# Index products, a transpose, query spreading and five residual adds put in other places of a two-layer decoder step

### What does this kernel compute?

```python
s = einsum('bqhd,bsd->bqhs', qi, ki)                       # indexer, 4 heads of 64
score = einsum('bqhs,bqh->bqs', relu(s), wi) * IDX_SCALE   # causal, then top_k of 64 keys
o = sparse_attend(q, gather(k, idx), gather(v, idx), valid)
h = h + o @ w_attn_out                                     # layer 0
h = h + conv_ffn(rmsnorm(h))                               # w_up 1024 x 5632, w_down 2816 x 1024
h = h + (gelu(gate) * rglru(conv(x))) @ w_rec_out          # layer 1
h = h + conv_ffn(rmsnorm(h))
y = rmsnorm(h)
```

### What was edited?

Six places move; the same values are computed.

- At the start ScalarE scales the first half of x before it rounds weight unit 0, not after.
- The indexer's products stand whole after unit 4, ahead of unit 5; before, they stood inside unit 5 behind ten of its matmuls.
- The spreading of the sample queries moves from unit 15 into unit 14; three of the sample dot products on VectorE come one step later.
- The last turn of a head (v7, step 28) writes bank B, as all others do, and waits for `o_lo` of head 2 as they do; before, it wrote bank E after `so_done`.
- In the output rounds of layer 1 (k == 3) GpSimd, not VectorE, adds the residual of chunks 0 to 4.
- In the same rounds the weight splits and chunk splits stand in another order: `hi(r0 + DC)` after five chunks, not three, and `lo(r0 + DC)` after the residual of chunk 5, with `chunk_rest` of chunk 4 ahead of that residual.

```diff
+ADDED_BY_POOL = 5
...
-            hi(0)
             act.wait_ge(r0tok_done, 1)
             nc.scalar.activation(xtok[:, 0, :], xtok[:, 0, :], ACT.Copy, scale=r0tok[:, 0:1]).then_inc(xn0, 1)
+            hi(0)
...
-                bank = E if n == len(TURNS) - 1 else B
-                nc.scalar.copy(tok[:, :, h * P:(h + 1) * P], bank[:, TP:2 * TP]...)
+                nc.scalar.copy(tok[:, :, h * P:(h + 1) * P], B[:, TP:2 * TP]...)
...
-                if u == 15:
+                if u == 14:
                     for t in range(2):
                         act.wait_ge(q_turned, t + 1)
...
-                    if k == 3 and n == 2:
-                        hi(r0 + DC)
-                if k == 1:
-                    hi(r0 + DC)
+                hi(r0 + DC)
...
-                if 16 <= u < 19:
-                    sample_dots(u - 15)
+                if 17 <= u < 20:
+                    sample_dots(u - 16)
...
-                        dve.wait_ge(acc_read, before(u) + 1)
-                        v.tensor_tensor(hT[:, n, :], hT[:, n, :], y32[:, n % 4, :], ALU.add).then_inc(h_added, 1)
-
-                if k == 3:
-                    lo(r0 + SLOTS + 1)
-                    for n in range(DC - 3):
-                        residual(n)
-                        if n in (0, 1):
-                            lo(r0 + SLOTS + 2 + n)
-                        if n:
-                            chunk_rest(k, n - 1)
-                    lo(r0 + DC)
-                else:
-                    for n in range(DC - 3):
-                        residual(n)
+                        if n >= ADDED_BY_POOL:
+                            dve.wait_ge(acc_read, before(u) + 1)
+                            v.tensor_tensor(hT[:, n, :], hT[:, n, :], y32[:, n % 4, :], ALU.add).then_inc(h_added, 1)
+
+                for n in range(DC - 3):
+                    residual(n)
+                    if k == 3 and n < SLOTS - 1:
+                        lo(r0 + n + 5)
+                    if k == 1:
                         chunk_rest(k, n)
-                residual(DC - 3)
+                    elif n:
+                        chunk_rest(k, n - 1)
                 if k == 3:
                     chunk_rest(k, DC - 4)
-                else:
-                    lo(r0 + DC)
+                residual(DC - 3)
+                lo(r0 + DC)
...
-                last = n == len(TURNS) - 1
-                if last:
-                    pe.wait_ge(so_done, 1)
-                elif at > LG + 4:
+                if at > LG + 4:
                     pe.wait_ge(o_lo, lows(at - LG - 5))
...
-                    elif u == 5:
-                        between = lambda i: index_products() if i == 6 else None
...
-                        between = lambda i: turn_picked() if i == 6 else None
-                    elif u == 15:
-                        between = lambda i: spread_queries() if i == 4 else None
+                        between = lambda i: turn_picked() if i == 6 else spread_queries() if i == 8 else None
...
+                if u == 4:
+                    pe.wait_ge(x_kept, 6)
+                    pe.wait_ge(roped, 3)
...
-                    pe.wait_ge(kv_kept, len(TURNS))
...
             def add_squares(k):
                 for c in range(DC):
                     n = DC * (k - 1) + c
+                    if k == 3:
+                        for added in (0, 1) if c == 0 else (c + 1,):
+                            if added < ADDED_BY_POOL:
+                                pool.wait_ge(acc_read, before(U_ROUT) + added + 1)
+                                g.tensor_tensor(hT[:, added, :], hT[:, added, :], y32[:, added % 4, :], ALU.add).then_inc(h_added, 1)
```

More of the change, by code:

```diff
@@ L685, in keep_turned @@
                 tok = ktok if kind == "k" else vtok
-                bank = E if n == len(TURNS) - 1 else B
-                nc.scalar.copy(tok[:, :, h * P:(h + 1) * P], bank[:, TP:2 * TP].rearrange("p (t d) -> p t d", t=2)).then_inc(kv_kept, 1)
+                nc.scalar.copy(tok[:, :, h * P:(h + 1) * P], B[:, TP:2 * TP].rearrange("p (t d) -> p t d", t=2)).then_inc(kv_kept, 1)
             def swap_halves(u):
@@ L1587, in turn_token_major @@
                 src = kT[:, h, :] if kind == "k" else vT[:, h % 2, :]
-                bank = E if last else B
-                t_.transpose(bank[:, TP:TP + P], src[:, 0:P], ident)
-                t_.transpose(bank[:, TP + P:2 * TP], src[:, P:TP], ident).then_inc(kv_turned, 1)
+                t_.transpose(B[:, TP:TP + P], src[:, 0:P], ident)
+                t_.transpose(B[:, TP + P:2 * TP], src[:, P:TP], ident).then_inc(kv_turned, 1)
             def head_logits(h):
@@ L1645, in spread_queries @@
                     ins.then_inc(q_turned, 1)
[L1647 to L1665, removed]
             def late_scores():
@@ L1743, in _ @@
                     unit(u, aH, aL, between=between)
+                if u == 4:
+                    pe.wait_ge(x_kept, 6)
+                    pe.wait_ge(roped, 3)
+                    pe.wait_ge(wi_kept, 1)
+                    pe.wait_ge(cb_in, 16)
+                    for t in range(2):
+                        t_.transpose(E[:, 4 * t:4 * t + 4], wiT[:, t * P:(t + 1) * P], ident[0:IH, 0:IH])
+                        t_.transpose(E[:, 64 + ID * t:64 + ID * t + ID], kiT[0:ID, t * P:(t + 1) * P], ident[0:ID, 0:ID])
+                    t_.transpose(E[0:NS, 192:256], kiT[0:ID, TP:T], ident[0:ID, 0:ID])
+                    t_.matmul(E[0:32, 16:24], cb[0:IH, CB_REP:CB_REP + 32], wiT[:, TP:T], start=True, stop=True).then_inc(wi_turned, 1)
+                    pe.wait_ge(ki_twice, 1)
+                    for ih in range(IH):
+                        r = slice(ID * (ih % 2), ID * (ih % 2) + ID)
+                        t_.matmul(AB[:, ih % 2, (ih // 2) * TP:(ih // 2 + 1) * TP], qiT[r, ih // 2, P:TP], kiT[r, 0:TP],
+                                  start=True, stop=True)
+                    for ih in (0, 2):
+                        ins = t_.matmul(C[:, ih // 2 * P:ih // 2 * P + P], qiT[0:ID, ih // 2, 0:P], kiT[0:ID, 0:P], start=True, stop=True)
+                    ins.then_inc(idx_mm, 1)
                 if u == 6:
```

### Where does the old version spend its time?

One profiled execution on the slowest core, in us unless ns is written; L12 is line 12 of the kernel. 1 busy time (PEld: TensorE's weight loads), 2 busy tenths in 40 slices (PEclk: granted clock), 3 DMA queues, 4 the chain that ended last, 5 costly groups with the idle time before them and its releaser, 6 DMA issues.

```text
span 597.4 us, 12720 instructions
## 1 busy us (share of the span) xinstructions
PE 580.2 (97%) x5009; PEld 501.2 (84%) x5009; DVE 461.1 (77%) x927; ACT 368.6 (62%) x625; POOL 220.5 (37%) x216
## 2 busy tenths in 40 slices
PE   7999998999999999999999999998999999999995
PEld 6888787988888888888888888786888888888885
DVE  4799899556887877788668898799887778785542
ACT  6974566576675656565555788755756566664322
POOL 3242328723364545452000212224645544432220
PEclk9999999999999999999999999999999999999998
DMA  9949678319776667688997862064766666779602
GB/s 264 261 132 262 181 196 266 109 54 294 236 201 191 204 187 204 189 232 233 265 269 211 236 177 72 2 177 137 208 195 200 193 196 201 226 216 242 182 9 74
DMA packets 205421, 113.29 MB, mean 190 GB/s; under 512 B 5561, under 2 KB 202217, under 8 KB 205337
## 3 DMA queue, kind: packets, MB, share of 16 engines
q1 hardware_dynamic: 203169, 106.33, 62.8%
q0 software_dynamic: 1680, 5.79, 2.9%
q10 hardware_dynamic: 512, 0.35, 0.2%
HBM read 108.83 MB, written 3.86 MB: 189 GB/s over the span
## 4 chain that ended last, share of the span: by engine, by line
PE 75%; DVE 17%; ACT 4%; issue 2%; POOL 1%; ACTq 0%; DVEq 0%; POOLq 0%
PE acc L1519 22%; PE acc L1516 22%; PE acc L1513 22%; DVE w_lo L977 6%; ACT w_hi L592 1%; DVE area L1107 1%; PE misc L1869 1%; PE acc L1698 1%; DVE scratch L1057 1%; PE acc L1700 1%; PE acc L1699 1%; PE acc L1539 1%; DVE area L1058 1%; PE misc L1636 1%; DVE aL L986 1%
## 5 line engine op out<-in xcount | busy, mean ns | idle before, releaser
L1513 PE MATMUL acc<-aH,w_hi 128*128 128x264 f16 (+1 forms) x888 | 245.1, 276 | 2.3 <-DVE aL L986 1.4
L1516 PE MATMUL acc<-aL,w_hi 128*128 128x264 f16 (+1 forms) x888 | 245.1, 276 | 0.0
L1519 PE MATMUL acc<-aH,w_lo 128*128 128x264 f16 (+1 forms) x888 | 245.0, 276 | 0.0
L977 DVE SCALAR_TENSOR_TENSOR w_lo<-stage,w_hi 128x1024 f16<-128x1024 f32 (+1 forms) x155 | 206.3, 1337 | 27.6 <-ACT w_hi L592 27.4
L592 ACT ACTIVATE w_hi<-stage 128x1024 f16<-128x1024 f32 (+1 forms) x155 | 171.4, 1110 | 32.1 <-PE acc L1519 25.2
L1513 PE MATMUL acc<-zH,w_hi 128*128 128x264 f16 x384 | 106.0, 276 | 0.0
L1516 PE MATMUL acc<-zL,w_hi 128*128 128x264 f16 x384 | 106.0, 276 | 0.0
L1519 PE MATMUL acc<-zH,w_lo 128*128 128x264 f16 x384 | 106.0, 276 | 0.0
L1513 PEld LDWEIGHTS acc<-aH,w_hi 128*128 128x128 f16 (+1 forms) x888 | 87.0, 98 | 16.4 <-DVE aL L986 1.9
L1516 PEld LDWEIGHTS acc<-aL,w_hi 128*128 128x128 f16 (+1 forms) x888 | 88.3, 99 | 13.5
L1519 PEld LDWEIGHTS acc<-aH,w_lo 128*128 128x128 f16 (+1 forms) x888 | 88.3, 99 | 12.6
(11 more groups left out here) (414 smaller groups left out, 938.8 us busy)
## 6 DMA issues: line engine op xcount, KB each, us to landing
stage<-in_w_ffn_up SPq DMA_DIRECT2D x88, 512.0 KB, 4.7
stage<-in_w_ffn_down SPq DMA_DIRECT2D x32, 704.0 KB, 5.9
stage<-in_w_attn_in SPq DMA_DIRECT2D x22, 512.0 KB, 5.7
stage<-in_w_rec_in SPq DMA_DIRECT2D x16, 512.0 KB, 4.5
stage<-in_w_attn_out SPq DMA_DIRECT2D x8, 512.0 KB, 5.1
stage<-in_w_rec_out SPq DMA_DIRECT2D x8, 512.0 KB, 3.8
area<-in_w_attn_in SPq DMA_DIRECT2D x4, 512.0 KB, 4.7
area<-in_x_prompt SPq DMA_DIRECT2D x2, 512.0 KB, 4.7
```

The costliest lines, as they stand in the source:

```text
L977: v.scalar_tensor_tensor(low, stage[:, place_in_line(u) % 4, 0:n, 0:cols], WSCALE, high, ALU.mult, ALU.subtract).then_inc(lo_done, 1)
L1513: t_.matmul(out, high[:, c, :], xH[:, x0 + c, :], start=first and c == 0, stop=False)
L1516: t_.matmul(out, high[:, c, :], xL[:, x0 + c, :], start=False, stop=False)
L1519: ins = t_.matmul(out, low[:, c, :], xH[:, x0 + c, :], start=False, stop=last and c == n - 1)
```

### How long did it take before?

| | |
|---|---|
| profiled execution, its own time | 599.21 us |
| its span | 597.4 us |
| granted TensorE clock, mean | 0.996 |
| PE (TensorE) busy | 580.2 us, 97% |
| DVE (VectorE) busy | 461.1 us, 77% |
| ACT (ScalarE) busy | 368.6 us, 62% |
| POOL (GpSimd) busy | 220.5 us, 37% |
| PE idle in 400 to 420 us | 2.1 us of 20 |
| PE idle in 85 to 105 us | 2.2 us of 20 |
| PE idle in 25 to 65 us | 0 |

### Did it help?

The kernel now needs 0.65% more time.

The changed kernel took 602.74 us (median; 602.07 to 606.07), the kernel before 599.77 us: ratio 1.0065, 95% interval 1.0046 to 1.0084, so it is slower by 0.65%. Two things add up in this: the work arrives later in every execution, and about half of the executions are slower still, at a lower mean clock of TensorE.

| mean granted clock | executions | times, us | mean |
|---|---|---|---|
| 0.996 to 0.998 | 5 | 602.07 to 602.74 | 602.40 |
| 0.994, 0.995 | 6 | 603.48 to 606.07 | 604.59 |

What follows compares the result with a forecast made beforehand. TensorE, busy 97% of the span, was taken to bound the kernel. The sum was 599.45 + 0.7 (first layer's front) + 0.4 (last turn) + 0.5 (output rounds) = 601.05; forecast 601.0 us, range 599.3 to 602.8.

Steps and rivals of the forecast that it cites:

- The index products wait 1.1 us: Indexer's products, ahead of unit 5: they arrive 1.1 us earlier than behind ten matmuls and wait that long for the rotated key.
- absorbed between 85 and 105 us: First layer: some lateness may be absorbed there, where TensorE waits 2.2 us for work that VectorE paces.
- +0.7: First layer's front: its changes were counted together as 0.7 us added to the time.
- Start, 0.35 us back: Kernel start: ScalarE no longer rounds a weight ahead of x, so TensorE's second group of transposes regains 0.35 us.
- The moved dot products and queries change no amount of work: First layer, 85 to 105 us: moving them leaves the amount of work there the same; no separate cost in the sum.
- The last turn of a head, +0.4 us: Last turn, in bank B: waits 0.9 us for head 2's low part, at least 0.3 given back; 0.4 us added.
- Output rounds of layer 1, +0.5 us: Layer 1 output rounds: VectorE sheds 2.1 us, GpSimd adds give back 2.4, adds and split come later; 0.5 us added.

### Why was the prediction wrong?

The forecast was 601.0 us, 1.55 us (0.26%) over the 599.45 us of the kernel before. The loss was 3.0 us by the medians, 0.65% by the ratio. The median lies inside the stated range, near its end, but the loss is more than twice the forecast, and that the number is inside says little for the sum: two of its costs came true, a gain was sized too small, one cost was half of the measured one, and two that it put at nothing were not nothing.

**Main cause.** The indexer's products stand ahead of weight unit 5, where TensorE has nothing to do until the rotated key is there. Moved alone in the kernel before, they took it from 599.74 to 601.46 us (ratio 1.0025); put back alone in the changed kernel, they brought the ratio from 1.0065 to 1.0034. The move costs in two ways. First, lateness in every execution: TensorE is idle for 1.05 us and comes out 1.15 us late, and 0.7 of that is still there at 130 us (0.70 with the move alone, 0.75 by taking it back). Second, TensorE's clock: with the products there and TensorE idle ahead of them, 22 of 50 executions of six kernels ran at a mean granted clock of 0.993 to 0.995; with the products back inside unit 5, none of 18 did, and of the kernel before 2 of 50. A trace of one such execution has TensorE idle for about 1 us up to 27.8 us and then 3.4 us at the lower of its two rates, 1.2 GHz, from 29.0 us, while it was busy; that costs 1.7 us. In the changed kernel the low executions took 604.59 us on average and the others 602.40, so with six of eleven low this adds 1.2 us to the mean. That every low execution has such a stretch is not shown: one was traced, and its 1.7 us are less than the 2.2 us between the two averages.

With the products still one unit earlier TensorE was idle 3.8 us, all four executions were low, the trace has 6.8 us at half speed right behind the wait, and the time was 608.29 us. The Trainium skill, "TensorE: Matmul & The Clock Gate", "What's actually happening", says that the full rate has to be earned by activity and that the array's rate is set by how busy it has been of late, half or full; the traces agree, with 0.50 and 1.00 and mixtures of them only where a window straddles the change.

**Step by step.**

- *The index products wait 1.1 us: right in size, wrong in what it is worth.* The trace had 1.05 us of idleness and 1.15 us of lag. **The step that failed is that a wait was priced by its own length alone: the clock was not in the sum**, and it cost 1.2 us on average. The prediction also let some of the lateness be absorbed between 85 and 105 us, though its sum takes nearly nothing for it (1.1 - 0.35 = 0.75 against +0.7). With the move alone 0.45 us was absorbed, most of it at 66 us, by a wait of 0.47 us for a copy by ScalarE, and next to nothing between 85 and 105 us. With the products one unit earlier still, the 5.94 us more at 30 us were 5.98 at 130 us.
- *Start, 0.35 us back: larger.* The lag before the products was -0.66 us; in eight other traces with this start it was -0.19 to -0.93, so the size is uncertain. It is a gain, so it does not explain the loss.
- *"The moved dot products and queries change no amount of work": true, and beside the point.* They change when work is ready. Between 50 and 106 us the lag grew by 0.64 us; with both put back it shrank by 0.12. The spreading in unit 14 waits 0.9 us for a copy by ScalarE, and the dots, one step later, make TensorE wait 0.8 us for the sample logits and 0.8 us for their weights. This was the term put at 0; it is worth 0.76. By the trace, the spreading's share was gone again at 94 us, where waits of 1.5 us for GpSimd had fallen away, and the growth to 106 us stands at the dots' two waits. The two moves were not put back one by one.
- *The last turn of a head, +0.4 us: right.* It waited 0.76 us for the low part of head 2, and the lag grew by 0.45.
- *Output rounds of layer 1, +0.5 us: half of the measured 0.98*, and the reason only half right. The prediction had VectorE slowed by five GpSimd adds of 0.88 us. In the trace GpSimd lost more: its adds took up to 1.7 us each, and VectorE stood idle for the activations they hold up. The trace before had such a case already, a GpSimd sum that began beside a weight split of VectorE:

```profile
402.99 1.21 DVE L977 SCALAR_TENSOR_TENSOR w_lo<-stage,w_hi 128x1024 f16<-128x1024 f32 x1
...
403.12 1.70 POOL L1909 TENSOR_TENSOR sqsum<-sqsum,sq 128x264 f32<-128x264 f32 x1 [0.34 <-ACT sq L611]
```

After the change:

```profile
395.51 3.34 POOL L1887 TENSOR_TENSOR hT<-hT,work 128x264 f32<-128x264 f32 x2 [6.73 <-DVE work L1262]
...
399.70 1.72 POOL L1887 TENSOR_TENSOR hT<-hT,work 128x264 f32<-128x264 f32 x1
...
402.27 0.93 POOL L1887 TENSOR_TENSOR hT<-hT,work 128x264 f32<-128x264 f32 x1
```

```profile
399.40 1.42 DVE L974 SCALAR_TENSOR_TENSOR w_lo<-stage,w_hi 128x1024 f16<-128x1024 f32 x1
400.75 0.97 DVE L983 SCALAR_TENSOR_TENSOR aL<-hT,gcol,aH 128x264 f16<-128x264 f32 x1
...
403.79 0.50 DVE L983 SCALAR_TENSOR_TENSOR aL<-hT,gcol,aH 128x264 f16<-128x264 f32 x1 [0.84 <-ACT aH L605]
405.47 0.49 DVE L983 SCALAR_TENSOR_TENSOR aL<-hT,gcol,aH 128x264 f16<-128x264 f32 x1 [1.19 <-ACT aH L605]
...
406.78 1.21 DVE L974 SCALAR_TENSOR_TENSOR w_lo<-stage,w_hi 128x1024 f16<-128x1024 f32 x1
```

```profile
ACT aH L605 <- POOL hT L1887: 8.4, 5, 4.0
```

These are GpSimd's timeline, VectorE's and what ScalarE waited for, all of the changed kernel. The adds beside weight splits take nearly twice as long as the later ones, and VectorE's two idle times wait for ScalarE, which waits for the adds. The last of VectorE's rows is the weight split of the first MLP unit, which ends at 407.99 us; TensorE waits 1.1 us for it. Neither part explains the loss alone: with the five adds back on VectorE and the split left late, the rounds still cost 1.12 us; with the split back early and the adds left on GpSimd, they cost 0.74; with both back, 0.0. Two chains end at the same unit, late by 1.1 and 0.7 us, and undoing one leaves the other.

The lags of the profiled execution sum up as -0.66 + 1.15 (products, and -0.06 behind them) + 0.64 (queries, dots) + 0.45 (turn) - 0.01 + 0.98 (rounds) = 2.49 us. With 1.2 us for the clock that is 3.7 us; the ratio says 3.9 (0.0065 x 599.8).

**What stays open.** Why the same 1 us of idleness lowers the clock in some executions only: of ten executions with the queries and dots put back, which keep the wait, none was at 0.995 or less (one, at 0.996, was 2.1 us above the next). Four dummy matmuls in the wait left one of four low, which is too few to say that idleness alone is the condition. Where the products stand and the idleness ahead of them are so far one cause, not two parted ones. A trace shows the fall right behind the wait, not what else it takes.

### What carries over to other kernels?

- Where TensorE is the bound, put small products that wait for another engine behind enough big matmuls of a unit that is ready: ten matmuls ahead covered the 1.1 us here. A short wait is not worth only its length; look at the granted clock of every timed execution, not only at the one profiled.
- If a stretch has two chains that end at one instruction, undoing one part shows little: put each back alone and both together before the cause is named.
- Do not count on a later wait to swallow an earlier delay. Here a wait of 0.47 us at 66 us swallowed 0.33 us. The 2.2 us of waits between 85 and 105 us swallowed nearly nothing of the delay from the products: with the products moved alone they were as long as before, so what they wait for came later too. That it depends on TensorE's own results is the likely reason, and was not tested.

### What did the runs show of the hardware?

- About 1 us of idleness at 27 us was followed, in the trace that caught it, by 3.4 us at half clock that began 1.2 us after work had resumed; 3.8 us of idleness by 6.8 us that began 0.8 us after.
- A GpSimd add of two 128x264 f32 tiles is listed with 0.93 to 1.01 us in the later output rounds of layer 1, and with 1.67 (3.34 for two) to 1.72 us where it started beside a weight split on VectorE (two SBUF inputs). A VectorE split of a chunk (also two SBUF inputs) took 0.97 us where such GpSimd work was under way, and 0.49 us in the kernel before at 399.17 us, where none was. The Trainium skill, "SBUF — State Buffer", "Who interferes with whom", says that a VectorE operation with two inputs in SBUF contends with a GpSimd operation that reads SBUF, by an exclusive lock, and that one with at most one such input does not, outside the modes that use both ports; the trace agrees: VectorE's products of a PSUM bank with a tile took 0.42 us beside the adds and without them.
